# Tanh of the input gate kept in its PSUM bank, and read there by VectorE

**Profile.** How to read it: one execution, slowest core, us unless ns; L and a number is a source line. 1 busy time by engine, 2 the same in 40 slices (tenths; PEclk the granted TensorE clock), 3 DMA queues, 4 the chain that set the end, 5 groups by cost and what they waited for, 6 DMA issues and landing times.

```text
span 868.8 us, 14953 instructions; the slowest of 8 cores (857.9 to 868.8 us)
## 1 busy us (share of the span) xinstructions
PE 783.0 (90%) x4716; PEld 458.2 (53%) x4716; DVE 589.7 (68%) x893; ACT 479.1 (55%) x743; POOL 363.1 (42%) x321
## 2 busy tenths in 40 slices
PE   2899999898898999999998999999898999896783
PEld 1444468444343577566444487576343468762462
DVE  1366562458778783646998785555899786568977
ACT  4323340546776864446865764527774765268852
POOL 4004441102765643114665645113574554125672
PEclk9999999999999999999999999999999999999996
DMA  9997999999795799894999699894989792700004
GB/s 173 185 161 136 192 173 206 180 162 168 123 197 74 105 188 190 175 150 64 148 162 224 94 168 172 178 164 67 138 143 179 137 194 30 118 1 0 1 25 170
DMA packets 103021, 119.79 MB, mean 138 GB/s; under 512 B 2464, under 2 KB 97568, under 8 KB 102944
## 3 DMA queue, kind: packets, MB, share of 16 engines
q0 software_dynamic: 78816, 79.43, 64.5%
q1 hardware_dynamic: 24128, 39.40, 14.7%
HBM read 183.57 MB, written 14.68 MB: 228 GB/s over the span
## 4 chain that ended last, share of the span: by engine, by line
PE 49%; DVE 21%; DMA 12%; issue 9%; ACT 6%; POOL 1%; DVEq 1%; ACTq 0%; SPq 0%; POOLq 0%
PE ps L904 10%; PE ps L871 8%; PE ps L882 7%; PE ps L951 6%; PE ps L929 6%; DMA stg<-a_pk 6%; PE ps L921 5%; DVE XC L1444 4%; DVE THI L1497 4%; DMA vw<-a_pk 3%; DMA x<-xa 2%; DVE TH L1398 2%; PE ps L856 2%; DVE GU L1402 2%; PE ps L963 2%
## 5 line engine op out<-in xcount | busy, mean ns | idle before, releaser
L882 PE MATMUL ps<-hTA,stg 128*128 128x512 bf16 x1024 | 237.7, 386 | 16.8 <-DVE TH L1398 10.4
L882 PEld LDWEIGHTS ps<-hTA,stg 128*128 128x128 bf16 x1024 | 99.3, 99 | 137.6 <-issue 31.4
L777 POOL TENSOR_TENSOR vn<-TH,GU 128x512 bf16<-128x512 f32 x64 | 87.3, 1364 | 126.0 <-DVE TH L1409 124.2
L1444 DVE SCALAR_TENSOR_TENSOR XC<-ps,par_sb,XC 128x511 f32<-128x511 f32 x144 | 107.7, 748 | 15.2
L904 PE MATMUL ps<-stg,vn 128*128 128x256 bf16 x1024 | 114.7, 273 | 2.2 <-POOL vn L777 1.2
L904 PEld LDWEIGHTS ps<-stg,vn 128*128 128x128 bf16 x1024 | 100.0, 98 | 15.7 <-issue 3.0
L921 PE MATMUL ps<-hTB,winB 128*128 128x512 bf16 x384 | 90.7, 379 | 4.8 <-DVE XC L1444 2.9
L929 PE MATMUL ps<-hTB,winB 128*128 128x512 bf16 x384 | 88.9, 382 | 3.7 <-DVE TH L1409 2.0
L687 POOL DMA_DIRECT2D stg<-a_pk x56 | 51.9, 929 | 77.3 <-PE ps L904 32.5
L792 POOL TENSOR_TENSOR AQ<-AT 128x512 f32<-128x512 f32 x42 | 47.5, 1146 | 71.1 <-ACT AT L1111 71.1
L1132 ACT ACTIVATE vn<-ps 128x512 bf16<-128x512 f32 x64 | 37.1, 593 | 64.1 <-PE ps L871 64.0
(11 more groups left out here) (126 smaller groups left out, 1180.1 us busy)
## 6 DMA issues: line engine op xcount, KB each, us to landing
stg<-a_pk POOLq DMA_DIRECT2D x56, 1024.0 KB, 12.7
xa<-x SPq DMA_DIRECT2D x40, 512.0 KB, 8.9
stg<-b_out POOLq DMA_DIRECT2D x12, 768.0 KB, 10.3
x<-xa SPq DMA_DIRECT2D x12, 512.0 KB, 9.6
winB<-b_in POOLq DMA_DIRECT2D x4, 1536.0 KB, 38.2
out<-xa SPq DMA_DIRECT2D x12, 512.0 KB, 5.5
vw<-a_pk POOLq DMA_DIRECT2D x4, 1024.0 KB, 23.0
rt<-x SPq DMA_DIRECT2D x4, 512.0 KB, 7.7
```

The source lines that it names most:

```text
L777: e.tensor_tensor(out=vn[:, :, cc * 128:(cc + 1) * 128], in0=TH[cc % 2][:, :].rearrange("p (j t) -> p j t", j=4), in1=GU[cc % 2][:, :].rea ...
L882: ins = e.matmul(b[:, :], lhsT=wt[:, h, dk, n0:n0 + 128], rhs=hTA[:, dk, :], start=(dk == 0), stop=(dk == 7))
L1444: ins = e.scalar_tensor_tensor(out=xc_buf(m)[:, sh:512], in0=x_bank(m)[:, 0:512 - sh], scalar=par[:, P_CW + t * 12 + c:P_CW + t * 12 + c + 1],
```

**Old kernel.**

| | before |
|---|---|
| median of 3 runs | 871.96 us (869.02 to 874.09) |
| profiled execution, slowest core | 868.8 us |
| spans of the 8 cores | 857.9 to 868.8 us |
| TensorE (PE) busy | 783.0 us, 90% |
| VectorE (DVE) busy | 589.7 us, 68% |
| ScalarE (ACT) busy | 479.1 us, 55% |
| GpSimd (POOL) busy | 363.1 us, 42% |
| chain that ended last | PE 49%, DVE 21%, DMA 12%, issue 9%, ACT 6% |

**Reference program.**

```python
def rglru_mixer(h, w_in, conv_w, conv_b, gate_a_w, gate_a_b, gate_x_w, gate_x_b, lam, w_out):
    xb, g = jnp.split(h @ w_in, 2, axis=-1)
    xc = ...                       # causal convolution of width 4 over xb, plus conv_b
    r = jax.nn.sigmoid(xc_by_head @ gate_a_w + gate_a_b)
    i = jax.nn.sigmoid(xc_by_head @ gate_x_w + gate_x_b)
    log_a = -RG_C * r * jax.nn.softplus(-lam)
    a = jnp.exp(log_a)
    mult = jnp.sqrt(-jnp.expm1(2.0 * log_a))
    bterm = mult * (i * xc)
    _, hseq = lax.associative_scan(_linear_combine, (a, bterm), axis=1)
    y = hseq * jax.nn.silu(g)
    return y @ w_out
```

**Change tried.** The tanh of the input gate writes into the PSUM bank that it reads, and VectorE's product reads it there and writes the SBUF tile THI. The wait for the buffer of THI moves with the write from ScalarE to VectorE. The bank counts as taken out when the product is done (`s_ix`), where it was when the tanh was done (`s_thi`).

```diff
@@ taken_out
-        table = {"V": s_vg, "U": s_GU, "G": s_TG, "S": s_SS, "O": s_rA, "R": s_thr, "I": s_thi,
+        table = {"V": s_vg, "U": s_GU, "G": s_TG, "S": s_SS, "O": s_rA, "R": s_thr, "I": s_ix,
                  "GB": s_tgb, "oB": s_rB, "P": s_rP}
@@ gate_tanh (ScalarE)
                 w.wait_ge(s_I, m + 1)
-                was = had(m, THI, THI2)
-                if was is None:
-                    w.wait_ge(s_oA, 32)
-                elif was >= 0:
-                    w.wait_ge(s_y, was + 1)
-                    w.wait_ge(s_hs, min(was + 1, ALONE))
-                e.activation(out=thi_buf(m)[:, :], in_=bank_of[("I", m)][:, :], func=AF.Tanh, scale=0.5,
+                e.activation(out=bank_of[("I", m)][:, :], in_=bank_of[("I", m)][:, :], func=AF.Tanh, scale=0.5,
                              bias=bx[:, c:c + 1]).then_inc(s_thi, 1)
@@ gated_inputs (VectorE)
                 w.wait_ge(s_thi, m + 1)
                 w.wait_ge(s_cv, m + 1)
-                e.scalar_tensor_tensor(out=thi_buf(m)[:, :], in0=thi_buf(m)[:, :], scalar=1.0,
+                was = had(m, THI, THI2)
+                if was is None:
+                    w.wait_ge(s_oA, 32)
+                elif was >= 0:
+                    w.wait_ge(s_y, was + 1)
+                    w.wait_ge(s_hs, min(was + 1, ALONE))
+                e.scalar_tensor_tensor(out=thi_buf(m)[:, :], in0=bank_of[("I", m)][:, :], scalar=1.0,
                                        in1=xc_buf(m)[:, :], op0=ALU.add, op1=ALU.mult).then_inc(s_ix, 1)
```

**Effect.** Slower: a run takes 0.61% more time than it did.

The kernel became slower: 876.50 us against 870.64 us in the medians of twelve runs each, ratio 1.0061 with a 95% interval of 1.0043 to 1.0080, or +5.3 us. (Two of the twelve runs after and one of those before were in a slower state of the chip, in which some cores are granted a lower clock; the ratio leaves them out, and without them the median after is 875.67 us.) The median of 876.50 us lies just outside the range of 866.0 to 876.0 us. The slowdown is under 1%, but clear of the noise, and the prediction had said no change.

The account below looks back on a forecast made before the run. The prediction took the whole kernel to be bound mostly by TensorE. From 871.96 us it took off a gain of 0.5 us and added a cost of 0, giving 871.5 us, range 866.0 to 876.0.

Parts of the forecast that it names:

- So the cost is 0.: PSUM bank of the I tile: holding it until VectorE's product, no longer only until the tanh, delays nothing; cost 0.
- one stretch at 406 us: Change from V to U tiles: bank held 6.7 us longer, next user begins at 417.90, product ends at 413.71, 4.2 us left.
- its sign of being wrong: Slower if VectorE lags by more than those 4.2 us in other stretches, or if a PSUM write by ScalarE is dearer.
- The last stage: There the I tile two steps on takes the bank and needs a copy XCB that VectorE makes after this product anyway.
- The slower case: A TensorE stall of about 2 us in each of three mixed stages, about 878 us; chance of slower 0.15.
- The gain: VectorE's product: 53 ns x 48 products = 2.5 us; 0 to 1.5 us reach the end, likeliest 0.5 us.
- The 53 ns: VectorE's product: 732 ns with two SBUF operands, against 679 ns for the output gate's product with one in PSUM.
- TensorE's waits for the bf16 copy XCB: Mostly the copy XCB, 13.5 us in nine waits; the product stands ahead of only some of these.
- Contention as the source of the 53 ns: VectorE's product: the 53 ns over the output gate's product read as contention with GpSimd's work in SBUF.

**Why the prediction was wrong.**

**The main cause.** The change was forecast at 871.5 us, no difference, and came out 0.61% slower. The bank of the input gate's tile is now released by VectorE's product instead of ScalarE's tanh, and at two of the 48 tiles the next user of that bank is TensorE's first output unit of layer A, which was ready earlier. It idles 2.3 us each time, and often its granted clock falls behind the idle time. With the change made at these two tiles alone the kernel was 8.3 us slower (ratio 1.0095); with it made at the 46 others, 3.8 us faster (0.9956); with only the release moved and nothing in PSUM, 8.2 us slower (1.0094).

**The step that failed: "So the cost is 0."** The prediction took one stretch at 406 us, where VectorE lags most, as the worst, with the bank held 6.7 us longer and 4.2 us of slack, and concluded for all the others. That stretch is indeed harmless: after the change the unit that takes over the bank there has no wait for the product. But it was picked by how long VectorE lags, and the slack has two sides. The other side is how fast the banks go round. At 406 us the six units between were all long: the seventh began 12.5 us after the I matmul. At 298 us four of the six were half transposes (four short matmuls each), and the turn took 5.6 us. VectorE's lag there was ordinary: the bank was held 3.9 us longer, from the tanh's end at 301.6 us to the product's end at 305.5 us. That is less than the 4.2 us which the prediction named as the lag to watch for, so its sign of being wrong would not have shown the case. The trace before already held the answer: the output unit started at 303.33 us and the product at 304.73 us. A unit that takes over a bank ran ahead of the instruction that was to release it. In the third mixed stage, at 702 us before the change, no transposes stand between the two output-gate tiles and the output units, and there the change brings no wait.

**The last stage: the reason missed, the cost of 0 held.** The argument was that the I tile two steps on takes the bank and needs a copy that VectorE makes later anyway. At 826 to 834 us TensorE puts three partial output units between two tiles, so the bank comes round to the I tile one step on, and TensorE waits 1.3 us for the product. But before the change it waited 1.67 us for the output gate's product right behind that point, and after it only 0.22 us: the next unit starts 2.26 us after the R matmul in both.

**A stall costs more than its length, which the forecast left out.** The slower case was priced at 2 us in each of three stages, 878 us; there were two stalls of 2.3 us. Yet the two tiles cost 8.3 us and not 4.6. The output unit behind the idle time took 5.2 to 5.6 us in place of 3.66 in most cores, because TensorE's granted clock fell: over 12 us around the first stall it was 1.00 in all eight cores before, and 0.86 in seven of eight with the two tiles alone changed. 2.3 + 1.7 = 4.0 us a time, twice, is 8.0 of the 8.3 us. A core whose clock stays up pays less (its unit took 3.95 us), but the time is that of the slowest. The lower clock followed 15 of the 16 idle times with the two tiles alone changed, 12 of 16 with only the release moved, and 9 of 16 with the full change (one execution each); in the kernels without the idle time it stayed at 1.00 there.

**The gain: right mechanism, size too small.** The 53 ns a product were foretold and measured as 51 (732 to 681 ns). Forecast of this at the end of the kernel: 0.5 us. Measured with the 46 harmless tiles: 3.8 us. Two terms were missing. GpSimd also works faster, its busy time falls from 363.1 to 356.3 us, with its output product from 1392 to 1316 ns (364.2 us and 1394 ns with only the release moved); and ScalarE's tanh falls from 691 to 663 ns. VectorE's own busy time falls by 4.6 us in the mean of the cores, where 2.5 us were counted; 2.2 us of it are the products. And the prediction looked for the gain in TensorE's waits for the bf16 copy XCB, which stay at 12.4 us with the 46 tiles; what falls are its waits for layer A's gating tile TH, from 14.2 to 11.8 us (13.8 us with only the release moved; all means of the eight cores). Which part of the 3.8 us goes by which of these wasn't separated.

**Contention as the source of the 53 ns.** The prediction took the 53 ns for contention with GpSimd's work in SBUF. The median product took 681 ns before and 680 after; what went are the long ones, with a maximum of 1437 ns before and 692 after (1430 ns with only the release moved). The Trainium skill, SBUF — State Buffer, section "SBUF: two separate sides", says that VectorE and GpSimd share a port pair under an exclusive lock: a VectorE instruction with two SBUF inputs and a GpSimd instruction that reads SBUF contend for it, and the later one waits until the other is done. By that rule moving one input to PSUM takes the product out of the contest. The rows agree on both engines, as GpSimd's output product fell from 1392 to 1316 ns; that the lock is what made the long products long was not tested by itself.

**Why the release can't simply stay with the tanh.** VectorE reads the bank until the product is done, so a matmul must not write it before. The Trainium skill, PSUM — Partial Sum Buffer, section "PSUM bank collisions raise a hardware error", adds that two engines on one bank and the same partitions at once raise an error, and that a reader mostly gets wrong data. No run here tried that. Moving the product ahead of the taps in the two slots removes the two waits of 2.3 us instead: 870.1 us, ratio 0.9982 (0.9958 to 1.0005).

**What to carry to other kernels.**

When a change holds a PSUM bank longer, look up for every holder the unit that takes its bank next, and compare in the trace before the start of that unit with the end of the instruction that will release it; one negative slack is enough, and it is likeliest where short units (transposes) turn the banks fast, not where the engine that releases lags most. Price a stall of TensorE at more than its length if the granted clock falls behind it: here 2.3 us cost some 4. Before counting a new wait as a loss, look whether it only takes the place of one that stood right behind it. And a change that loses as a whole may be good in most of its places: here 46 of 48 tiles gained 3.8 us and two lost 8.3.

**What the runs showed of the hardware.**

- With the two tiles alone changed, TensorE idled 2.3 us behind 1.9 us of short transposes. The granted clock was then 0.86 over 12 us in seven of eight cores, and the 32 matmuls behind the idle time took 5.25 to 5.46 us in place of 3.66. The eighth core had the same stall, kept 1.00, and took 3.95 us for them. Where the same transposes were followed by no idle time, the clock stayed at 1.00 in all eight cores. Whether the transposes have a part in it was not tested.
- A tanh of 128x512 took 663 ns from PSUM to PSUM and 691 ns from PSUM to SBUF.
- In the slowest core's trace VectorE's product of one PSUM and one SBUF operand never took over 692 ns, and with two SBUF operands up to 1437 ns, at the same median (680 and 681 ns). GpSimd's busy time fell with it, from 363.1 to 356.3 us.
